# A new table of turns for the MLP's side work on ScalarE, VectorE and GpSimd, and another order at its end

## What was changed

The tables that say at which turn (G, n) each sum, high part and low part of the hidden operands is made are replaced. GpSimd makes one long low part in a group where it made two, and B22 of the first two quarters goes to VectorE. The squared ReLU of groups 13, 14 and 15 is made in groups 17, 18 and 21. The squares and the statistics of the second norm are spread over groups 0 to 6 instead of 0 to 2. The first copy and the sixth weight's high part are made before the last operands of group 0. At the end GpSimd scales the third pair of output tiles, in group 31, where VectorE did; GpSimd's scalings come after its product 3 instead of after its product 6; the squares of the output have four buffers instead of two; and the order of the last sums and statistics is another.

```diff
-SUM_AT = {(6, 0): (0, N_T1), (6, 6): (0, N_T3), (7, 0): (0, N_T2), (7, 6): (0, N_T4),
-          (17, 0): (1, N_T1), (17, 6): (1, N_T3), (18, 0): (1, N_T2), (18, 6): (1, N_T4),
-          (21, 0): (2, N_T1), (21, 6): (2, N_T3), (22, 0): (2, N_T2), (22, 6): (2, N_T4),
-          (25, 0): (3, N_T1), (25, 6): (3, N_T3), (26, 0): (3, N_T2), (26, 6): (3, N_T4)}
-HIGH_AT = ({(15, n): (0, n) for n in range(PRODUCTS)} | {(19, n): (1, n) for n in range(PRODUCTS)}
-           | {(21, 2): (2, N_B21), (21, 4): (2, N_B22), (22, 2): (2, N_T3), (23, 0): (2, N_B11), (23, 1): (2, N_T1),
-              (23, 2): (2, N_T2), (23, 4): (2, N_T4)}
-           | {(25, 2): (3, N_B21), (25, 4): (3, N_B22), (26, 0): (3, N_T1), (26, 2): (3, N_B11), (26, 4): (3, N_T3),
-              (27, 0): (3, N_T2), (27, 2): (3, N_T4)})
-REST_AT = {(15, 1): (0, N_B11), (15, 3): (0, N_T1), (15, 6): (0, N_T2), (16, 0): (0, N_T3), (16, 2): (0, N_T4),
-           (19, 1): (1, N_B11), (19, 3): (1, N_T1), (19, 6): (1, N_T2), (20, 0): (1, N_T3), (20, 3): (1, N_T4),
-           (22, 3): (2, N_T3), (23, 1): (2, N_B11), (23, 3): (2, N_T1), (23, 6): (2, N_T2), (24, 0): (2, N_T4),
-           (26, 3): (3, N_T1), (27, 0): (3, N_B11), (27, 1): (3, N_T3), (27, 3): (3, N_T2), (27, 6): (3, N_T4)}
-POOL_REST_AT = {(16, 0): (0, N_B21), (16, 4): (0, N_B22), (20, 0): (1, N_B21), (20, 4): (1, N_B22),
-                (23, 4): (2, N_B21), (23, 6): (2, N_B22), (27, 4): (3, N_B21), (27, 6): (3, N_B22)}
+SUM_AT = {(8, 0): (0, N_T1), (8, 6): (0, N_T3), (9, 0): (0, N_T2), (9, 6): (0, N_T4),
+          (17, 0): (1, N_T1), (17, 3): (1, N_T3), (17, 6): (1, N_T2), (18, 0): (1, N_T4),
+          (21, 0): (2, N_T1), (21, 3): (2, N_T3), (21, 6): (2, N_T2), (22, 0): (2, N_T4),
+          (24, 6): (3, N_T1), (25, 0): (3, N_T3), (25, 3): (3, N_T2), (25, 6): (3, N_T4)}
+HIGH_AT = ({(15, 0): (0, N_B11), (15, 2): (0, N_T1), (15, 3): (0, N_T2), (15, 4): (0, N_B21), (15, 5): (0, N_T3),
+            (15, 6): (0, N_B22), (16, 0): (0, N_T4)}
+           | {(19, 0): (1, N_B11), (19, 2): (1, N_T1), (19, 3): (1, N_T2), (19, 4): (1, N_B21), (19, 5): (1, N_T3),
+              (19, 6): (1, N_B22), (20, 0): (1, N_T4)}
+           | {(21, 2): (2, N_B21), (21, 4): (2, N_B22), (22, 1): (2, N_T3), (22, 3): (2, N_T4), (23, 0): (2, N_B11),
+              (23, 2): (2, N_T1), (23, 3): (2, N_T2)}
+           | {(24, 2): (3, N_B21), (24, 4): (3, N_B22), (25, 1): (3, N_T1), (25, 2): (3, N_B11), (25, 4): (3, N_T3),
+              (26, 0): (3, N_T2), (26, 2): (3, N_T4)})
+REST_AT = {(15, 1): (0, N_B11), (15, 3): (0, N_T1), (15, 6): (0, N_T2), (16, 0): (0, N_T3), (16, 1): (0, N_B22), (16, 3): (0, N_T4),
+           (19, 1): (1, N_B11), (19, 3): (1, N_T1), (19, 6): (1, N_T2), (20, 0): (1, N_T3), (20, 1): (1, N_B22), (20, 3): (1, N_T4),
+           (22, 3): (2, N_T3), (22, 6): (2, N_T4), (23, 1): (2, N_B11), (23, 3): (2, N_T1), (23, 6): (2, N_T2),
+           (26, 0): (3, N_T1), (26, 3): (3, N_B11), (26, 6): (3, N_T3), (27, 0): (3, N_T2), (27, 3): (3, N_T4)}
+POOL_REST_AT = {(16, 0): (0, N_B21), (20, 0): (1, N_B21), (23, 0): (2, N_B21), (24, 0): (2, N_B22), (27, 0): (3, N_B21),
+                (28, 0): (3, N_B22)}
+SQUARE_AT = {G: G for G in range(13)} | {17: 13, 18: 14, 21: 15}
...
 # GpSimd
-                if FF2 + 12 < G < END - 1:
-                    scale_out(G - FF2 - 13)
+                    if G > FF2 + 12 and n == 3:
+                        scale_out(G - FF2 - 13)
...
 # ScalarE
-                    if G < FF2 and n in (4, 5):
-                        hidden_square(G, n - 1)
-                    if 0 < G <= FF2 and n in (0, 2):
-                        hidden_square(G - 1, 5 if n == 0 else 6)
+                    if G in SQUARE_AT and n in (4, 5):
+                        hidden_square(SQUARE_AT[G], n - 1)
+                    if G - 1 in SQUARE_AT and n in (0, 2):
+                        hidden_square(SQUARE_AT[G - 1], 5 if n == 0 else 6)
...
 # VectorE
-                    if FF2 + 12 < G < END - 1 and n == 6:
+                    if FF2 + 12 < G and n == (3 if G < END - 1 else 2):
                         g = G - FF2 - 13
                         dve.wait_ge(x1_in, 48)
-                        dve.wait_ge(op_low_p, 8 + g + 1)
+                        dve.wait_ge(op_low_p, len(POOL_REST_AT) + g + 1)
                         form_pair(g)
-                    if G == END - 1 and n == 0:
-                        scale_pair(2)
-                        form_pair(2)
                     if G == END - 1 and n >= 3:
                         form_last(n)
-                    if G == END - 2 and n == 4:
-                        add_y(1)
-                    if G == END - 1 and 1 <= n <= 4:
-                        add_y(n + 1)
-                    if G == END - 1 and n == 5:
+                    if (G, n) in ADD_Y_AT:
+                        add_y(ADD_Y_AT[G, n])
+                    if G == END - 1 and n == 6:
+                        add_last(y_seven, 1, 8)
                         add_last(y_six, 0, 7)
-                        add_last(y_seven, 1, 8)
```

More of the change, by code:

```diff
@@ L162 @@
 SUMS = 2 * (KD - 1)
+ADD_Y_AT = {(30, 1): 1, (31, 0): 2, (31, 1): 3, (31, 4): 4, (31, 5): 5}
+ADD_SQUARE_AT = {(0, 6): 1, (1, 0): 2, (1, 6): 3, (2, 0): 4, (2, 6): 5, (3, 0): 6, (3, 6): 7}
 LEAD = 32
@@ L512, in build @@
     x_sum2, x_sq2 = at("x_sum2", 188, [P, T]), at("x_sq2", 190.5, [P, 2, T])
-    newton2, var2 = at("newton2", 195.5, [P, T]), at("var2", 120, [P, T])
-    y_sum, y_sq = at("y_sum", 16, [P, T]), at("y_sq", 18.5, [P, 2, T])
+    newton2, var2 = at("newton2", 195.5, [P, T]), at("var2", 190.5, [P, T])
+    y_sum, y_sq = at("y_sum", 16, [P, T]), [at(f"y_sq{n}", kib, [P, T]) for n, kib in enumerate((18.5, 21, 46, 48.5))]
     y_six, y_seven, newton3 = at("y_six", 23.5, [P, T]), at("y_seven", 26, [P, T]), at("newton3", 28.5, [P, T])
@@ L758, in _ @@
                 load_block(G, A11)
-                if G == 4:
+                if G == 5:
                     sp.wait_ge(sq_ready, 2 * KD)
@@ L1540, in operand_wait @@
                     quarter = (G - FF2) // 4
-                    if n in (N_B21, N_B22):
+                    if (quarter, n) in POOL_REST_AT.values():
                         pe.wait_ge(op_low_p, turn_in(POOL_REST_AT, quarter, n))
@@ L1554, in bank_wait @@
                     pe.wait_ge(out_read, added(G - 2) + 7)
-                if G == 2 and n == 3:
+                if G == 5 and n == 3:
                     pe.wait_ge(rms_read, 3)
@@ L1582, in _ @@
                     multiply(G, n)
-                if G == 1:
+                if G == 4:
                     pe.wait_ge(sum_set, 2 * (KD - 1))
-                    pe.wait_ge(dve_read, 4)
+                    pe.wait_ge(dve_read, 3 * G + 1)
                     for half in range(2):
@@ L1597, in _ @@
             pe.wait_ge(out_read, added(END - 2) + 7)
-            last_stat(1, y_sum, sum_set, SUMS + 7, first=True)
-            last_stat(1, y_six, sq_ready, 2 * KD + 9, last=True)
+            last_stat(1, y_six, sq_ready, 2 * KD + 9, first=True)
+            last_stat(1, y_sum, sum_set, SUMS + 7, last=True)
             last_stat(0, y_sum, sum_set, SUMS + 7, first=True)
@@ L2056, in h_sum, with copy_out @@
                 high(h2_hi[n][:, b, :], h_bank(n), op_high)
+            def copy_out(G, n):
+                if G == 12 and n == 0:
+                    act.wait_ge(x1_in, 32)
+                A(out_piece(G, n), bank(G, BANK[n]), ACT.Relu if G < FF2 and n == 6 else ACT.Copy).then_inc(act_read, 1)
             act.wait_ge(out_done, 16 * 3)
@@ L2078, in _ @@
                     h_sum(b, N_T3)
+                    if b == 3:
+                        act.wait_ge(p_used, 1)
+                        copy_out(0, 0)
+                        product_high(0, SLOTS)
                     act.wait_ge(acc_read, 2 * pos + 2)
@@ L2088, in x1_square @@
                 A(x_sq2[:, (c - 1) % 2, :] if c else x_sum2[:], x1[:, c, :], ACT.Square).then_inc(sq_ready, 1)
[L2090 to L2094, removed]
             def hidden_square(G, n):
@@ L2125, in y_done @@
             def y_done(c):
-                if c >= 3:
-                    act.wait_ge(sum_set, SUMS + c - 2)
+                if c >= 5:
+                    act.wait_ge(sum_set, SUMS + c - 4)
                 act.wait_ge(y_formed, c // 2 + 1)
-                end_square(y_sq[:, (c - 1) % 2, :] if c else y_sum[:], x1_late[:, c, :])
-                y_weigh(c, slice(0, T))
+                end_square(y_sq[(c - 1) % 4][:] if c else y_sum[:], x1_late[:, c, :])
             for G in range(END):
@@ L2135, in _ @@
                     act.wait_ge(p_used, product(G, n) + 1)
-                    if G < ADDS and n in (0, 1, 2, 6):
+                    if G < ADDS and n in (0, 1, 2, 6) and (G or n):
                         copy_out(G, n)
-                    if product(G, n) + SLOTS < product(END, 0):
+                    if 0 < product(G, n) < product(END, 0) - SLOTS:
```

(32 more changed lines are left out.)

## The program it belongs to

```python
x = x + mixed @ p['w_out']
h2 = rms_norm(x, p['norm2_g'])
x = x + jnp.square(jax.nn.relu(h2 @ p['w_ff1'])) @ p['w_ff2']
...
y_prompt = rms_norm(xp, norm_f_g)
y_sample = rms_norm(xs, norm_f_g)
```

## The kernel as it stood

| | before |
|---|---|
| time, median of 3 runs | 1110.63 us (1110.38 to 1111.7) |
| the profiled execution's own time | 1106.96 us |
| its span | 1105.2 us |
| TensorE matmul busy | 1054.4 us (95%) |
| VectorE busy | 726.5 us (66%) |
| GpSimd busy | 605.2 us (55%) |
| ScalarE busy | 516.0 us (47%) |
| mean granted TensorE clock | 0.989 |

### Profiler output for the unedited kernel

The page is one execution under the profiler, slowest core; times in us unless marked ns, Lnnn a source line. Parts: engine busy times, 40 slices in busy tenths (PEclk is TensorE's granted clock), DMA queues, the critical chain, the costliest instruction groups (busy, mean ns, idle before and its releaser), DMA issues.

```text
span 1105.2 us, 23917 instructions
## 1 busy us (share of the span) xinstructions
PE 1054.4 (95%) x9493; PEld 986.6 (89%) x9493; DVE 726.5 (66%) x1270; ACT 516.0 (47%) x1039; POOL 605.2 (55%) x555
## 2 busy tenths in 40 slices
PE   9999999998999999999999998999999899999894
PEld 7977999987888888888899998899999898999893
DVE  7973778975666786772254456646344678878778
ACT  6343334533334333333411237767766856546353
POOL 7933466651422366423266665546554768786880
PEclk9999999999999999999999999999999999999997
DMA  7443542310101421222242222432223232322412
GB/s 256 103 87 59 97 115 68 121 32 3 42 4 49 141 58 49 77 77 77 60 145 74 76 77 77 170 98 86 87 80 93 67 96 71 89 73 77 170 49 96
DMA packets 48508, 94.66 MB, mean 86 GB/s; under 512 B 6632, under 2 KB 11120, under 8 KB 47952
## 3 DMA queue, kind: packets, MB, share of 16 engines
q1 hardware_dynamic: 43792, 83.12, 24.8%
q10 hardware_dynamic: 4608, 10.04, 4.5%
HBM read 82.68 MB, written 10.46 MB: 84 GB/s over the span
## 4 chain that ended last, share of the span: by engine, by line
PE 74%; DVE 14%; ACT 4%; issue 4%; POOL 3%; DMA 1%; SPq 0%; DVEq 0%; ACTq 0%; POOLq 0%
PE acc L904 16%; PE acc L1576 15%; PE wk L1576 12%; PE acc L905 10%; PE wk L1064 3%; PE wk L904 2%; DVE score L2302 1%; PE acc L1114 1%; DVE max L2296 1%; DVE invs L2444 1%; PE wk L905 1%; PE acc L1139 1%; DVE xT L2239 1%; PE wk L1443 1%; POOL w_lo L864 1%
## 5 line engine op out<-in xcount | busy, mean ns | idle before, releaser
L784 POOL TENSOR_TENSOR w_hi<-w_raw,ones_w 128x32 fp32r<-128x32 f32 x114 | 39.4, 345 | 236.8 <-PE acc L905 207.2
L787 POOL TENSOR_TENSOR w_lo<-w_raw,w_hi 128x512 fp32r<-128x512 f32 x114 | 162.9, 1429 | 9.5
L864 POOL TENSOR_TENSOR p_lo<-w_raw,p_hi 128x512 fp32r<-128x512 f32 x48 | 72.6, 1514 | 79.4 <-ACT p_hi L2031 77.9
L904 PE MATMUL acc<-h_hi,w_hi 128*128 128x384 f32 x292 | 105.7, 362 | 0.6 <-ACT gt L1925 0.6
L904 PE MATMUL acc<-h_lo,w_hi 128*128 128x384 f32 x292 | 98.7, 338 | 0.0
L904 PE MATMUL acc<-h_hi,w_lo 128*128 128x384 f32 x292 | 98.7, 338 | 0.0
L905 PE MATMUL acc<-h_lo,w_hi 128*128 128x256 f32 x292 | 81.5, 279 | 0.0
L905 PE MATMUL acc<-h_hi,w_lo 128*128 128x256 f32 x292 | 81.5, 279 | 0.0
L905 PE MATMUL acc<-h_hi,w_hi 128*128 128x256 f32 x292 | 81.5, 279 | 0.0
L785 POOL TENSOR_SCALAR w_hi<-w_raw 128x480 fp32r<-128x480 f32 x114 | 80.9, 710 | 0.1
L864 POOL TENSOR_TENSOR w_lo<-w_raw,w_hi 128x512 fp32r<-128x512 f32 x32 | 45.9, 1434 | 44.4 <-ACT w_hi L2031 44.2
(11 more groups left out here) (512 smaller groups left out, 3634.3 us busy)
## 6 DMA issues: line engine op xcount, KB each, us to landing
w_raw<-w SPq DMA_DIRECT2D x226, 256.0 KB, 2.7
a_even<-w SPq DMA_DIRECT2D x16, 256.0 KB, 2.9
line_scratch<-line ACTq DMA_DIRECT2D x8, 384.0 KB
xT<-xT SPq DMA_DIRECT2D x4, 640.0 KB, 6.7
x<-xT ACTq DMA_DIRECT2D x1, 2560.0 KB, 9.3
x_scratch<-x SPq DMA_DIRECT2D x1, 2560.0 KB, 9.1
x_late<-x_scratch SPq DMA_DIRECT2D x1, 2560.0 KB, 9.1
bias_p<-line_scratch SPq DMA_DIRECT2D x8, 256.0 KB, 4.1
```

The lines of the kernel that those rows point to most:

```text
L784: nc.gpsimd.tensor_tensor(hi[:, s, 0:LEAD], w_raw[:, r, 0:LEAD], ones_w[:], ALU.mult).then_inc(w_high, 1)
L787: nc.gpsimd.tensor_tensor(lo[:, s, :], w_raw[:, r, :], hi[:, s, :].bitcast(F32), ALU.subtract).then_inc(w_split, 1)
L864: nc.gpsimd.tensor_tensor(lo, factor(G, FACTOR[n]), hi.bitcast(F32), ALU.subtract).then_inc(pool_low, 1)
L904: mm(out[:, 0:CUT], w_, x_[:, k0 + b, 0:CUT], start=go, stop=end)
```

## Forecast, written ahead of the run

The prediction took TensorE as the MLP's bound, at 12.31 us a group. Gains of 14.1 us at the middle quarters and 1.5 at the end, less 0.5, sum to 15 us: 1096 us, between 1091 and 1102.5.

## On the chip

The edit saved 1.5% of the run time.

The changed kernel takes 1093.5 us (median of 4 runs, 1092.63 to 1094.82) against 1110.51 us before (4 runs, 1108.71 to 1111.7): ratio 0.9849, 95% interval 0.9832 to 0.9866. That is 17.0 us, or 1.5%, faster. The profiled execution took 1093.27 us, its span is 1091.4 us, 13.8 us under the first span of before.

What follows compares the result with a forecast made beforehand.

Steps and rivals of the forecast that it cites:

- Nothing else in the MLP is to be had: Whole MLP: only five stretches lose time against 12.31 us a group, 22.1 us in all, and no more can be won.
- five stretches with lost time: Four quarter starts and the last group of the MLP: losses of 3.7, 3.35, 3.9, 6.15 and 5.0 us.
- Most of 17.1 us at the four middle quarters should go; I leave 3 us: Starts of the quarters, where operands are split: 14.1 us won; 3 us left since VectorE takes over two low parts.
- The arithmetic of GpSimd: Last three quarter starts: two long low parts a group make 13.4 us, over 12.31; one makes 10.2 and fits.
- ScalarE's relief: First quarter: ScalarE, full at 11.95 of 12.30 us just before it, loses the squares of groups 13 to 15.
- I count 1.5 us won: Last group, VectorE the bound: one pair's scaling, some 2 us, goes to GpSimd and the final sum moves; 1.5 us won.
- 0.5 us lost: Groups 29 to 31: GpSimd's scaling now stands ahead of three weight parts, costing 0.5 us.
- The loss that was to make the kernel slower: VectorE frees accumulators late in groups 21 to 27, GpSimd's scaling delays 29 to 31: about 1113 us; slower 0.04.

## Review

### Why the prediction was right, and where its steps were not

The forecast was 1096 us, between 1091 and 1102.5; 1093.5 us were measured. The total came out, but two of its steps were wrong and nearly cancelled: the middle of the MLP gave 5.7 us less than forecast in the profiles, and its start, which the forecast put at nothing, 6.4 us. That they cancelled was luck.

**The main cause.** TensorE bounds the MLP, at 12.31 us for each of 32 groups; the change wins by taking waits out of it, not by taking out work. Two places make nearly all of the gain. At the third and fourth quarter, where the operands of the second matrix product are split, groups 23 and 24 went from 28.8 to 25.2 us and groups 27 and 28 from 31.1 to 25.3: 9.4 us. With GpSimd's two long low parts put back into one group there, at their old turns, and nothing else, the kernel took 1101.32 us instead of 1093.5, and these four groups 6.6 us more; this is the largest single cause. At the start, groups 0 to 5 went from 82.8 us to 76.4. With the squares and the mean of the second norm put back into groups 0 to 2 alone, the kernel took 1099.46 us, and those groups 5.2 us more; with the first copy put back alone, 1096.24 us (1093.11 to 1097.57, so the size is rough) and 2.9 us more in group 0. The rest of the change is about nothing: between the first profiles it won 0.4 us at groups 15 and 16 and 0.2 us from group 31 to the end, and groups 29 and 30 took 0.4 us more. Groups 19 and 20 took 1.4 us more than in the first profile of the kernel before and 0.1 us more than in a second one, in which the clock fell there as it did in the changed kernel; where it fell in neither, with the squares put back, they took 0.9 us more.

**"Nothing else in the MLP is to be had" was false.** The prediction listed five stretches with lost time, 22.1 us in all, and left out groups 0 to 3. They had lost 58.2 - 4 x 12.31 = 9.0 us, of which 1.1 us are the mean's own matmuls; they now take 50.7 us, and groups 0 to 5, among which the mean still falls, 6.4 us less. The losses came from ScalarE's copies out of the accumulator, of 0.4 us each. In group 0 the first copy stood behind the last operands of the hidden norm: TensorE waited 2.6 us and the granted clock was 0.90 over the group, against 1.2 us and 1.00 with the copy early. In group 1 a copy stood behind squares (0.6 us), in group 2 behind the second norm's root and the table load of 1.28 us ahead of it (1.6 us).

**"Most of 17.1 us at the four middle quarters should go; I leave 3 us" was half right.** It expected 14.1 us; 8.4 us came (0.4, -1.4, 3.6 and 5.8), or 9.6 with the second profile of the kernel before as the base. The arithmetic of GpSimd (five weight parts 6.9 us a group, a long low part 3.3, so one fits and two do not) came out at the third and fourth quarter: with one a group GpSimd was busy 22.05 us in groups 23 and 24, 11.0 a group where 10.2 had been worked out, and TensorE hardly waited; two in one group, put back, cost 6.6 us. The run that shows it also moved them later in the group, so the load alone is not shown to be the cause. At the first and second quarter the arithmetic missed the order: GpSimd's one low part is made of B21, whose high part ScalarE writes at turn 4, right behind a weight sum that VectorE makes only after TensorE has used product 4. In group 16 GpSimd stood idle for 4.9 us, then needed 4.3 and 2.5 us, and TensorE waited for the end of it. So ScalarE's relief was turned into a new wait. Swapping the high parts of B21 and T2, so that B21's came one turn earlier, and nothing else, brought the kernel to 1089.71 us and these four groups from 57.4 to 52.4 us (part of it the clock behind the wait in group 20). A mean load under 12.31 us does not show that a chain across three engines is ready in time.

**"I count 1.5 us won" at the end, "0.5 us lost" to GpSimd's scaling.** From group 31 to the end 0.24 us was won. Its matmuls end 2.2 us sooner, with one scaling of 2.17 us less on VectorE, and VectorE ends the last output piece 16.9 us into the stretch instead of 18.9. But from there to the first Newton step of the last norm it is now 2.9 us instead of 1.0, and from that step to the end 12.7 us in both: nearly all that was won is lost in this gap. Most of its growth goes with the final sums, now behind the last piece, and 0.6 us with a lower clock there (0.59; in the kernel with the squares put back, which has the same end and had a clock of 1.00, the gap was 2.3 us). Yet with the sums put back alone the stretch was 32.7 us, no shorter than 32.4, since VectorE then ends the last piece later. What would shorten the end stays open. Groups 29 and 30 took 0.4 us more, near the 0.5 us forecast for GpSimd's scaling, but that the scaling is the reason is not shown: in the run with the sums put back they took 24.64 us, as before the change, with the scaling where the change has it. The loss that was to make the kernel slower, accumulators freed late by VectorE in groups 21 to 27, did not come: groups 21, 22, 25 and 26 took 12.3 us each, and in group 27 TensorE waited 0.3 us for VectorE.

**17.0 us in the medians, 13.8 in the first two spans.** A second profile of the kernel before is 3.1 us longer than its first: 1.6 us ahead of the MLP, which the change does not touch, and 1.5 us inside it, 1.3 of them at groups 19 and 20. In group 20 TensorE waits 2.5 us in both profiles. In the first it went on at a clock of 1.00; in the second the granted clock was then 0.50, the lower of its two levels, 1.2 GHz. The Trainium skill, in "TensorE: Matmul & The Clock Gate", section "What's actually happening", says that the array falls to 1.2 GHz after idle time and is released by activity; the second profile agrees (0.50 over 2.5 us behind the wait, then back), the first does not show it at this wait. So this wait cost 1.3 us beyond itself in one execution and nothing in another. The first profile has its low clocks behind other waits (0.89 in group 23's stretch, 0.91 in group 27's), where the second has 1.00, and the two agree on the length of these pairs of groups within 0.04 us: there the lower clock cost nothing. Of six waits of over 2 us that TensorE has in the 32 groups before, one is left after. With the first profile of the kernel before as the base, the MLP won 441.02 - 426.52 = 14.5 us, with the second 442.55 - 426.52 = 16.0 us.

### What to carry to other kernels

When a bound engine has a steady beat, compare every group with the beat before saying where time can be won; groups 0 to 3 lost 7.9 us here beyond their own matmuls, more than the start of any quarter. For an engine off the bound, check two things: that its load fits in a beat, and that the chain from the release it waits for to the result needed, with every wait in it, fits in the distance that buffers allow. A side task with a long single instruction belongs behind the short ones that the bound engine needs next, or must be startable early enough.

### What the runs showed of the hardware

A long low part on GpSimd took 2.93 us at its shortest and 4.28 us beside one on VectorE, and VectorE's 1.5 us or, beside GpSimd's work, 3.2 (the mean of two). VectorE's timeline in group 16 of the changed kernel, where GpSimd ran a long part from 865.17 to 869.45 us and a weight part from there to 871.94:

```profile
865.17 1.49 DVE L2770 TENSOR_TENSOR hid_lo<-hid_raw,hid_hi 128x1280 fp32r<-128x1280 f32 x1
866.81 6.48 DVE L2770 TENSOR_TENSOR hid_lo<-hid_raw,hid_hi 128x1280 fp32r<-128x1280 f32 x2 [0.15 <-ACT hid_hi L2037]
```

Both start at 865.17 us. GpSimd's 4.28 us are VectorE's 1.49 and then 2.8 more, near its shortest time; VectorE's next two take 6.48 us instead of 3.0, and GpSimd's weight part 2.53 us where others take 1.3. Read so, the two engines take turns by whole instructions instead of sharing. The Trainium skill says the same in "SBUF — State Buffer", section "SBUF: two separate sides": a VectorE instruction with two inputs from SBUF and a GpSimd instruction that reads SBUF need a common pair of ports; the one that starts first holds it to its end, and the other is blocked. These numbers agree. Busy time of either engine therefore holds some of the other's time too. That two loads which each fit in a beat can be too much together follows from it, but no run here shows it.

That the clock falls behind a wait of 2.5 us in one execution and not in another was the other surprise. The changed kernel and four of the kernels made from it keep a wait of 2.2 us in group 20: in four of these five profiles the clock falls behind it and the group takes 16.7 us, in the fifth it stays at 1.00 and the group takes 16.2. This may be a part of why the kernel before, which has more such waits, scatters, from 1106.6 to 1114.0 us over all its timed runs here, against 1092.6 to 1094.8 in four runs of the changed one; no run separates it from the rest of the scatter.
